# A two-layer hybrid decoder step on one core: both layers in one planned order, the output projection chunk by chunk with weights loaded per chunk, post-norm beside it

## The edit

The loop over layers is gone: `plan()` now lists the steps of both layers, head and tail included, and orders them together; there is one block for the program. The output projection runs chunk by chunk: for each of 3 chunks, all 8 output blocks, with their weights loaded and split anew, so 24 loads per layer instead of 8. These use two raw buffers (`w_raw` and the memory of `state9`) and three split buffers, the third in the memory of `ret_q` and `sb_q`; DVE makes their low parts instead of GpSimd. Post-norm, residual, store and the next layer's pre-norm of a chunk are steps of their own, in quarters of two blocks, which may be placed beside the projection of the next chunk. The next layer begins chunk-major with its first two weight blocks. Row sums stay in PSUM for the norm, instead of a copy in `gate`. The last gate is applied per chunk. At the start the first x chunk comes in four loads, constants come after x, and the copy of x to `yT` is dropped (the residual of layer 0 reads `xT`).

```diff
+NB = len(PROJ)
+LOADS = NB + CH * KB
+OUT_K = [0, 1, 2, 3, 4, 6, 7, 5]
+QUARTERS = KB // 2
+def loads():
+    out = []
+    for l in range(DEPTH):
+        out += [(name, index_of(name, j, l)) for name, j in PROJ] + [("out", (l, c, f)) for c in range(CH) for f in range(KB)]
+    return out
+def in_state9(i):
+    return i % LOADS == 1 or (i % LOADS >= NB and i % 2 == 1)
+def slot(i):
+    return i % LOADS % 2 if i % LOADS < NB else (i % LOADS - NB) % 3
+def low_by_dve(i):
+    return i % LOADS == 1 or i % LOADS >= NB
+def helper(q):
+    return "POOL" if q in (1, 2) else "DVE"
...
+        sequence = [(i, c) for c in range(CH) for i in (0, 1)] + [(i, c) for i in range(2, NB) for c in range(CH)]
...
+            for f in range(KB):
+                i = base + NB + c * KB + f
+                step = ("proj", i, c)
+                los = [(helper(q), ("splo", l, c, q)) for q in (QUARTERS - 2, QUARTERS - 1)] if f == 0 else []
+                last = g.add("PE", step, 3.86, last, low_of(i), *los, rank=1)
+                tail.append(step)
+                g.add("ACT", step, 0.95, PEn(*step), DVEn(*tail[-3]) if len(tail) >= 3 else None, rank=0)
+                g.drain[step] = ACTn(*step)
+                g.add("DVE", step, 0.55, ACTn(*step), rank=0)
+            g.add("PE", ("root_y", l, c), 0.65, DVEn("proj", base + NB + c * KB + KB - 1, c), DVEn("post", l, 0, QUARTERS - 1) if c == 2 else None, rank=0)
+            g.add("ACT", ("root_y", l, c), 1.15, PEn("root_y", l, c), rank=0)
+            for q in range(QUARTERS):
+                e = helper(q)
+                g.add("DVE", ("post", l, c, q), 1.0, ACTn("root_y", l, c), rank=0 if c == 2 else 2)
+                g.add(e, ("res", l, c, q), 1.0 if e == "DVE" else 1.9, DVEn("post", l, c, q), SPn("oldx", l, c), rank=0 if c == 2 else 2)
...
-    head = [("wload", 2), ("root_x", 0), ("sum_x", 1), ("norm", 0), ("root_x", 1), ("norm", 1), x[0], ("sum_x", 2), ("root_x", 2), ("norm", 2),
-            y[0], x[1], y[1], x[2], ("whi", 2), ("wlo", 2), ("wload", 3), y[2]]
...
-    for i in range(first, len(BLOCKS) - 2):
-        blocks = project(*BLOCKS[i])
-        tail += [("whi", i + 1), ("wlo", i + 1)]
-        for c in range(CH):
-            tail += [("wload", i + 2)] * (c == CH - 1) + [blocks[c]] + [("split", c)] * (i == first)
-    x, y = project("out", KB - 2), project("out", KB - 1)
-    n = len(BLOCKS)
-    tail += [("whi", n - 1), ("wlo", n - 1), x[0], y[0], ("wload", n), x[1], ("root_y", 0), y[1], ("post", 0), x[2], ("whi", n), ("wlo", n),
-             ("root_y", 1), y[2], ("wload", n + 1), ("post", 1), ("root_y", 2), ("sum_x", 0), ("whi", n + 1), ("post", 2), ("wlo", n + 1)]
+    return plan().order()
...
+        over = ExitStack()
+        ret_q, sb_q = (over.enter_context(nc.sbuf_tensor(name, [P, NT], F32)) for name in ("ret_q", "sb_q"))
+        over.close()
+        w_hi3, w_lo3 = sb("w_hi3", [P, NT], F32R), sb("w_lo3", [P, NT], F32R)
+        raw9 = state9[:].rearrange("p b n -> p (b n)")
...
-                sp.dma_start(MX[:, :, cs(0)], io["xT"][:, :, cs(0)]).then_inc(s_chunk[0], 16)
+            for q in range(QUARTERS):
+                two = slice(2 * q, 2 * q + 2)
+                sp.dma_start(MX[:, two, cs(0)], io["xT"][:, two, cs(0)]).then_inc(s_part[q].sem, s_part[q].mark(0, 16))
...
-        l = loop.enter_context(nc.Fori(0, DEPTH))
...
+                if n == NB + 1:
+                    act.wait_ge(s_stout.sem, s_stout.at(l * PAIRS + PAIRS - 1))
+                else:
+                    wait_weights(act, i - (1 if 3 <= n <= NB else 2))
+                sg = signal_of(i)
+                of = l * len(BLOCKS) + (n if n < NB else NB + (n - NB) % KB)
+                act.dma_start(raw_of(i), io["w"][of]).then_inc(sg.sem, sg.mark(i, 16))
...
-        nc.sync.sem_clear(range(min(nums), max(nums) + 1))
-        nc.all_engine_barrier()
-        loop.close()
```

More of the change, by code:

```diff
@@ L211, in order @@
             free[e] = start + cost
-            end[n] = start + cost + (0.25 if e == "PE" else 0.05)
-            if e == "SP":
-                end[n] += 2.2
+            end[n] = start + cost + self.land[n]
             self.start[n] = start
@@ L233, in penalty, with PEn, ACTn, DVEn @@
         return 0.02 * self.rank[n] if n[0] == "PE" else 0.25 * self.rank[n]
+def PEn(*step): return ("PE", step)
+def ACTn(*step): return ("ACT", step)
+def DVEn(*step): return ("DVE", step)
+def POOLn(*step): return ("POOL", step)
+def SPn(*step): return ("SP", step)
+def low_of(i):
+    return ("DVE" if low_by_dve(i) else "POOL", ("wlo", i))
+def last_proj(i):
+    return PEn("proj", i, LOAD[i][1][1] if LOAD[i][0] == "out" else CH - 1)
 def plan():
     g = Plan()
-    g.done, g.start, g.drain = {}, {}, {}
@@ L239, in plan @@
-    for e, s in (("DVE", ("proj", ("sq", 0), 2)), ("ACT", ("proj", ("sk", 0), 2)), ("PE", ("proj", ("sk", 0), 2)), ("PE", ("proj", ("sq", 0), 2))):
-        g.done[(e, s)] = 0.3
-    U = len(UNITS)
[L242 to L251, removed]
+    for q in range(QUARTERS):
+        g.done[SPn("x", 0, q)] = 14.0 + 1.6 * q
@@ L256, in before_gate, with last_gate @@
+    def last_gate(use):
+        return DVEn("proj", W(*use), CH - 1) if use[0] == "sg" and use[1] % PAIRS == PAIRS - 1 else gate_end(use)
     def before_gate(use):
[L257 to L261, removed]
-    norms = []
[L264 to L267, removed]
-            for c in range(CH):
-                norms += [("ln_mean", c), ("ln_var", c)]
@@ L270, in plan @@
-    roots = [s for s in norms if s[0] in ("gn_var", "ln_var")]
[L271 to L283, removed]
-        for c in range(CH):
[L285 to L288, removed]
+        n = gates.index(use)
@@ new lines, in before_gate, with taps_end @@
+        return last_gate(gates[n - 1]) if n else None
+    def taps_end(J):
+        return DVEn("taps", CONV_K - 1, J)
+    g.add("DVE", ("consts",), 0.6, SPn("const",), rank=2)
+    consts = DVEn("consts",)
+    last = None
+    norms = []
+    for l in range(DEPTH):
+        for kind, j in LATE:
+            if kind == "gn":
+                j = l * PAIRS + j
+                norms += [("gn_mean", j, 0), ("gn_mean", j, 1), ("gn_var", j, 0), ("gn_mean", j, 2), ("gn_var", j, 1), ("gn_var", j, 2)]
+            else:
+                for c in range(CH):
+                    norms += [("ln_mean", l, c), ("ln_var", l, c)]
@@ L289, in plan @@
             x = PEn(*step)
             if name == "sq":
-                if j > 0:
-                    g.add("DVE", step, 0.85 if c == CH - 1 else 0.53, x, PEn("sample_z", j - 1), rank=0)
-                    g.drain[step] = DVEn(*step)
+                g.add("DVE", step, 0.85 if c == CH - 1 else 0.53, x, PEn("sample_z", j - 1) if j else None, rank=0)
+                g.drain[step] = DVEn(*step)
             elif name == "sk":
-                if j > 0:
-                    g.add("ACT", step, 0.47, x, PEn("sample_z", j - 1), SPn("vout", j - 1), rank=0)
-                    g.drain[step] = ACTn(*step)
+                g.add("ACT", step, 0.47, x, PEn("sample_z", j - 1) if j else None, SPn("vout", j - 1) if j else None,
+                      PEn("root_y", l - 1, c) if l and i == 1 else None, rank=0)
@@ L311, in plan @@
             elif name == "ca":
-                g.add("ACT", step, 0.47, x, rank=0)
+                g.add("ACT", step, 0.47, x, hx_end, kept, rank=0)
                 g.drain[step] = ACTn(*step)
@@ L320, in plan @@
                 g.add("DVE", step, 0.55, a, src, rank=0)
                 g.drain[step] = DVEn(*step)
-            if name in ("cb", "rg", "sg", "cg") and c == CH - 1:
+            if name in ("cb", "rg", "sg", "cg") and c == CH - 1 and i < NB - 1:
                 g.add("ACT", ("sigmoid", name, j), 3.7, ACTn(*step), rank=2)
                 g.add("DVE", ("gated", name, j), 1.26, ACTn("sigmoid", name, j), DVEn(*step) if name != "cb" else None, rank=1)
[L325 to L335, removed]
@@ new lines, in plan @@
+            if name in ("sv", "rv") and c == CH - 1:
+                for k in range(CH):
+                    v = ("vtok", name, j, k)
+                    g.add("PE", v, 0.72, ACTn("proj", base + i, CH - 1), consts, rank=1)
+                    war = None
+                    if j:
+                        war = PEn("ds9", j - 1, 1) if name == "rv" else PEn("sample_o", j - 1)
+                    g.add("ACT", v, 0.49, PEn(*v), war, rank=0)
+                    g.drain[v] = ACTn(*v)
+                if name == "sv":
+                    g.add("SP", ("vout", j), 1.3, ACTn("proj", base + i, CH - 1), ACTn("proj", W("sk", j), CH - 1), rank=1)
@@ new lines, in plan @@
+            if name == "cb" and c == CH - 1:
+                g.add("DVE", ("glu_rest", j), 1.75, DVEn("gated", "cb", j), taps_end(j - CB) if l else None, SPn("glu_rest", j - CB) if l else None, rank=2)
+                g.add("SP", ("glu_rest", j), 1.3, DVEn("glu_rest", j), rank=3)
+                prev = DVEn("glu_rest", j)
+                for s in range(1, CONV_K):
```

(158 more changed lines are left out.)

841 lines of the change are left out of this document (419 added, 422 removed).

## The computation

```python
D_MODEL, SEQ, DEPTH = 1024, 1024, 2          # 1024 prompt tokens + 8 x 4 sample tokens = 1056 columns
def mixer_layer(x, ...):
    h = rmsnorm(x, norm_pre)
    p = h @ w_in                              # 1024 -> 3840
    rq, rk, rv, rg, sq, sk, sv, sg, ca, cb, cg = split(p)
    o_r, S = retention(rope(rq), rope(rk), rv, S0)
    o_r = head_groupnorm(o_r, ret_gn_w) * silu(rg)
    o_s = stickbreak(sq, k_all, v_all, sb_bias, n_past) * silu(sg)
    o_c, buf_new = conv_module(ca, cb, buf, ...)
    o_c = o_c * silu(cg)
    y = concatenate([o_r, o_s, o_c]) @ w_out  # 1024 -> 1024
    return x + rmsnorm(y, norm_post), ...
for l in range(DEPTH):
    xp, ... = mixer_layer(xp, ...)            # the prompt
    xs, ... = mixer_layer(xs, ...)            # the samples, with states and paged caches
```

## Where the time went without the edit

| | before |
|---|---|
| median of 3 runs | 1488.14 us (1485.89 to 1491.5) |
| profiled execution, own time | 1489.72 us |
| its span in the profile | 1487.6 us |
| PE busy (TensorE matmul) | 1388.9 us, 93% |
| DVE (VectorE) busy | 849.0 us, 57% |
| ACT (ScalarE) busy | 745.2 us, 50% |
| POOL (GpSimd) busy | 600.3 us, 40% |
| mean granted TensorE clock | 0.975 |

### One profiled run, no edit

One profiled execution on the slowest core, in us unless ns is written; L12 is line 12 of the kernel. 1 busy time (PEld: TensorE's weight loads), 2 busy tenths in 40 slices (PEclk: granted clock), 3 DMA queues, 4 the chain that ended last, 5 costly groups with the idle time before them and its releaser, 6 DMA issues. The chain is left out here.

```text
span 1487.6 us, 22761 instructions
## 1 busy us (share of the span) xinstructions
PE 1388.9 (93%) x8344; PEld 1181.6 (79%) x8344; DVE 849.0 (57%) x1321; ACT 745.2 (50%) x1495; POOL 600.3 (40%) x471
## 2 busy tenths in 40 slices
PE   5999899999999999999749999999999999999995
PEld 3888689777788878999638887897868888789993
DVE  3527988975423654441653289899763245636117
ACT  4545433567426564542344555436673465647332
POOL 2525541455324652232444355433552345514216
PEclk8999999999999999999879999999999999999997
DMA  7412013111122101411234130131101321033113
GB/s 252 162 58 62 29 33 111 58 53 34 27 98 77 54 15 60 145 57 43 107 118 159 48 73 18 43 114 63 39 30 43 96 73 43 15 108 111 57 43 131
DMA packets 82758, 110.12 MB, mean 74 GB/s; under 512 B 16722, under 2 KB 68306, under 8 KB 82514
## 3 DMA queue, kind: packets, MB, share of 16 engines
q1 hardware_dynamic: 71120, 67.13, 13.9%
q10 hardware_dynamic: 11522, 41.48, 8.7%
HBM read 74.21 MB, written 27.88 MB: 69 GB/s over the span
## 5 line engine op out<-in xcount | busy, mean ns | idle before, releaser
L949 PE MATMUL ring<-H_hi,w_hi 128*128 128x352 f32 x1824 | 612.6, 336 | 8.4 <-DVE H_lo L826 3.5
L951 PE MATMUL ring<-H_hi,w_lo 128*128 128x352 f32 x1824 | 588.0, 322 | 0.0
L950 PE MATMUL ring<-H_lo,w_hi 128*128 128x352 f32 x1824 | 587.4, 322 | 0.0
L949 PEld LDWEIGHTS ring<-H_hi,w_hi 128*128 128x128 f32 x1824 | 344.3, 189 | 43.8 <-issue 17.7
L950 PEld LDWEIGHTS ring<-H_lo,w_hi 128*128 128x128 f32 x1824 | 345.4, 189 | 6.2 <-issue 1.3
L951 PEld LDWEIGHTS ring<-H_hi,w_lo 128*128 128x128 f32 x1824 | 344.2, 189 | 0.0
L1708 POOL TENSOR_TENSOR w_lo<-w_raw,w_hi 128x1024 fp32r<-128x1024 f32 x76 | 190.7, 2510 | 359.8 <-ACT w_hi L1171 359.8
L1763 POOL TENSOR_SCALAR attend<-attend 128x512 f32<-128x512 f32 (+4 forms) x144 | 189.1, 1331 | 166.4 <-ACT attend L1235 165.9
L1570 DVE SCALAR_TENSOR_TENSOR MX<-MX,vec_sb 128x1023 f32<-128x1023 f32 (+14 forms) x120 | 157.8, 1315 | 2.0
L1453 DVE SCALAR_TENSOR_TENSOR attend<-Z,vec_sb,attend 128x512 f32<-128x512 f32 (+4 forms) x144 | 85.2, 613 | 101.6 <-ACT attend L1243 100.9
L1527 DVE TENSOR_TENSOR sb_k<-sb_k,wide 128x352 f32<-128x352 f32 x42 | 28.6, 680 | 127.0 <-ACT wide L1327 126.1
(11 more groups left out here) (156 smaller groups left out, 1951.4 us busy)
## 6 DMA issues: line engine op xcount, KB each, us to landing
w_raw<-in_w ACTq DMA_DIRECT2D x76, 512.0 KB, 3.5
out_yT<-MX SPq DMA_DIRECT2D x6, 1408.0 KB, 9.2
attend<-out_yT SPq DMA_DIRECT2D x6, 1408.0 KB, 11.4
out_yT<-MX SPq DMA_DIRECT2D x12, 704.0 KB, 3.3
swapped<-raw_rot SPq DMA_DIRECT2D x144, 44.0 KB, 1.9
attend<-in_cache_k SPq DMA_DIRECT2D x96, 64.0 KB, 2.0
attend<-in_cache_v SPq DMA_DIRECT2D x96, 64.0 KB, 1.9
MX<-in_xT SPq DMA_DIRECT2D x3, 1408.0 KB, 12.0
```

The source lines that it names most:

```text
L949: nc.tensor.matmul(in_ring(step), a, x, start=(k == 0), stop=False)
L950: nc.tensor.matmul(in_ring(step), a, y, start=False, stop=False)
L951: last = nc.tensor.matmul(in_ring(step), b, x, start=False, stop=(k == KB - 1))
```

## Measured

New time over old: 0.9747, so faster.

| | before | after |
|---|---|---|
| median | 1487.02 us (1484.71 to 1491.5, 4 runs) | 1450.66 us (1446.49 to 1452.16, 4 runs) |
| ratio to before | | 0.9747, 95% interval 0.9715 to 0.9779 |
| span of the profiled execution | 1487.6 us | 1449.8 us |

A forecast was written before the change was run, and what follows sets the result against it. TensorE was taken to bound the kernel almost everywhere, leaving only holes to win. Gains of 30 (border), 9 (end), 4 (start) and 2 us (gate), 45 less 7 charged, made 38 us: 1450 us predicted, range 1430 to 1472.

The forecast's parts named there:

- The border: Between the layers: of 40 us lost to norms, residual, barrier and next pre-norm in series, 30 us gained.
- the chain of chunk 2: At the layer border: chunk 2 goes through in some 25 us, beside four block-chunks of 3.9 us each (15 us).
- the hole that stays: At the layer border: 10 us of the 40 us hole in TensorE's work were expected to remain.
- the old hole: Layer border before, 720 to 780 us: 118 matmuls, the work of 20 us, so 40 us lost.
- The tail: After the last projection matmul: one chunk's posts left instead of two, and no useless weight split, 9 us gained.
- The start: First 50 us, holding 126 matmuls with 29 us lost: four loads and later constants should give 4 us.
- the credit to the four loads: At the kernel's start: four loads, together with later constants, should give 4 us.
- The last gate by chunk: Applying the gate by chunk gives perhaps 2 us.
- 32 more weight blocks: Added weight loads and splits: some 3.2 us per block against 3.9 of matmuls, fitting barely; 7 us charged.
- The middle: Replanned middle of the layers: no term in the sum; loses some more only in the slower case of 1496 us.
- the ways to the slower side: Landing and DVE queueing lift a block to 4.9 us, 48 x 1.0 us lost, middle worse: 1496 us; slower 0.07.

## Looking back

### Why the total came out as predicted while several of its terms did not

The main cause of the 36 us is that the norms left the critical path. With the post-norms of chunks 0 and 1, and the residual, store and next pre-norm behind them, held until after the last output matmul and nothing else edited, the kernel took 1481.1 us instead of 1450.66; the border between the layers grew from 36.3 to 58.1 us and the tail from 15.1 to 27.6. That is at most 30 of the 36 us, as this order was harsher than the one before the change. The other 6 us are a balance: the rest of the rewrite saved about 15 us at the border and 4 at the start, and lost 13 in the middles of the layers.

The prediction named the norms as the mechanism and the border and the tail as the places, and the total (1450 forecast, 1450.66 measured) came out. That it came out within 1 us is luck: several terms were off, and under- and overestimates cancelled. The measured sizes of the start, the border and the middles below are counted to step 8 of the in-projection, where both kernels have run the same matmuls; where step 7 is used, it says so.

- **The border: 30 us forecast, 37.1 measured** (39.6 to step 7, which has ten matmuls of the middle ahead of it in the kernel before only). The direction and the chain were right: after the last output matmul the chain of chunk 2 runs beside four block-chunks of work. The chain took 28.6 us to the first projection matmul of chunk 2, against some 25 forecast, and the hole that stays (to step 7) is 36.3 - 6 x 3.87 = 13.1 us, against 10. Most of it is not waiting:

```profile
731.30:767.60 36.30, 33.64 (x175) 29.05 (x173) 22.98 (x42) 16.38 (x35) 14.11 (x13) 0.95 0.28 90
```

PE was busy 33.64 of 36.30 us there. It ran the row sums of the squares of chunk 2 ahead of the two steps of chunk 1, which began only at 752.0 us. The size of the old hole was the mis-sized term: 40 us were counted from 118 matmuls in a window of 60 us taken as 20 us of work. But 50 of the 118 were row sums of the norms, and to step 7 the hole was 75.9 - 23.2 = 52.7 us, some 50 without the ten matmuls. The forecast named the barrier only as one more part of the series. In the trace of before VectorE stood idle for 12.8 us at the layer's end: 9.4 with the stores and the barrier, and 3.4 more for the layer's constants, whose load was issued only behind them. Holding the norms back without that barrier gave a border of 58.1 us, 17.8 below the 75.9 of before (about 15 without the ten matmuls). How much of that is the barrier with the late load and how much the rest of the rewrite was not tried.
- **The layers overlapping.** With the pre-norm of layer 1 held until layer 0 was complete, and the post-norms left beside the projection, the kernel took 1459.0 us. So that overlap is worth 8.3 us: 13.5 at the border, less 5.8 that PE spends on the row sums of the squares inside the output projection instead, and 0.6 elsewhere.
- **The tail: 9 us forecast, 12.5 measured.** One chunk instead of two behind the last matmul, and no dead weight split. The forecast halved the stretch from 1465.4 to about 1483 us in which the posts of two chunks had run. There three post-norm instructions took 2.24 us, 0.75 each; in the new tail eight took 4.02 us, 0.50 each when back to back.
- **The start: 4 us forecast, 3.7 measured (6.1 to step 7), for another reason.** The step that failed is the credit to the four loads: with one load the kernel took 1452.4 us and its first projection matmul came at 20.7 us instead of 22.1. The gain is thus in the other parts of the new start, and the size came out by luck. The trace of before shows VectorE waiting 5.2 us there for a late load of constants, as at the border, 2.9 of them after its other operand was ready; what of the gain this is was not tried.
- **The last gate by chunk: 2 us forecast, none measured.** From the start of the last in-projection step to the first output matmul it took 3.8 us before and 4.2 after, and a step itself takes 3.9; PE had not been waiting there.
- **32 more weight blocks: 7 us charged, no loss seen.** Landing stayed at 3.5 us, and layer 1's output projection took 94.9 us against 96.8, with no wait of PE for a weight. The forecast that a block takes less time to prepare than its 3.9 us of matmuls held, although the split took 1.32 and 1.36 us on VectorE against the 1.1 to 1.3 estimated. The reason for the charge did not: VectorE's work was to fill over 30 us of a 31 us chunk of layer 0, and it was busy 19.2 us of 32 (from 662 us) and 24.9 of 33 (from 694 us).
- **The middle: nothing charged in the sum, 13.0 us lost** (17.8 from step 7). This is the largest miss, and it had stood only among the ways to the slower side. Planning both layers together also reordered the 500-odd us between head and output projection. With each engine's steps of the middle put back in the old order, the kernel took 1435.14 us, 15.5 less, and the middles 16.6 less. So the change could have been 3.5% faster, not 2.5%. Three things differ in the traces, and no run parts them. The same instructions took longer in the new order: the 120 convolution taps 1.38 us on average against 1.29. PE was idle 17.2 us in the middle of layer 1 instead of 13.3, with 10.4 us instead of 3.7 of waiting for the low parts that VectorE makes. And the granted clock stood at its lower level, 1.2 GHz, in eight stretches of 3.4 us in the two middles instead of four; an estimate from half the clock is 1.7 us each, up to 6.8 us of the 16.6.

Why the same VectorE instruction varies can be seen by sorting the 120 taps by whether a GpSimd instruction overlapped them. Without GpSimd they averaged 1.264 us in the kernel before, after, and with the old middle order. Beside GpSimd they averaged 1.377 us before, 1.496 after and 1.321 with the old order. The planner gives a tap one fixed price, so it cannot see what it places beside it. This is a reading of the traces; no run kept the order and took GpSimd away.

The Trainium skill's page "SBUF — State Buffer", section "Who interferes with whom", states that a VectorE instruction with two SBUF inputs contends with a GpSimd instruction that reads SBUF. The taps, with both tensors in SBUF, agree in part: 1.264 us alone, up to 3.384 beside GpSimd in the changed kernel. But it depended on the GpSimd instruction. In the kernel before, the 19 taps beside two-input instructions (TENSOR_TENSOR) alone averaged 1.572 us. The 32 beside one-input instructions (TENSOR_SCALAR, mostly `attend<-attend`) alone averaged 1.272, nearly as without GpSimd, although these read SBUF too; in the changed kernel 25 such taps averaged 1.331. The same section says that with at most one SBUF input (outside the 2-port modes) there is no contention. The post-norm instructions agree, beside two-input GpSimd instructions in both kernels. Before, they took the row factor from `gate` in SBUF; after, from PSUM:

```profile
L1697 DVE SCALAR_TENSOR_TENSOR MX<-MX,vec_sb,gate x48: 571/573/1275, 718.8 to 1480.7; 128x352 f32<-128x352 f32 x48
```

```profile
L1830 DVE SCALAR_TENSOR_TENSOR MX<-MX,vec_sb,Z x32: 569/574/581, 669.3 to 1441.6; 128x352 f32<-128x352 f32 x32
```

(min, median and max ns.) The longest fell from 1275 to 581 ns. The 48 posts took 35.7 us before and 27.5 after: beside GpSimd 0.844 us on average before and 0.572 after, alone 0.574 and 0.575. This small part of the change was not in the prediction. It shortened the posts of chunk 2 at the border and in the tail; what that is worth in the total was not tried.

### What to carry to other kernels

When a row norm follows a projection, finish one chunk of rows over all output blocks before the next chunk, even at the price of loading the weights once per chunk: here 32 extra loads of 512 KB cost PE no wait, and the norms of all but the last chunk ran beside the projection. If a planner reorders a part that already ran well, time that part in both traces between the same instructions; a good total can hide a loss, here 13 us beside a gain of 36. Cut the traces where both have run the same matmuls, or work that only moved across the cut is taken for a gain or a loss. And in a loop over layers, look at what the first instruction behind the closing barrier waits for: here 3.4 us went to constants that were loaded only behind it (read from the trace, not tried).

### What the runs showed of the hardware that was not expected

With its row factor in PSUM a VectorE instruction took as long beside GpSimd as alone: 0.572 and 0.575 us, where the form with that operand in SBUF took 0.844 beside it. A VectorE instruction with both tensors in SBUF was stretched beside two-input GpSimd instructions (1.572 us against 1.264) and hardly beside a one-input one (1.272). And splitting a load of 1408 KB into four of 352 KB did not start the work behind it earlier: the first projection matmul was at 22.1 us with four loads and at 20.7 with one.
